# RWKV-7 and mLSTM mixer layer on eight cores: paired TensorE products, a pre-scaled output weight, input scaling on ScalarE, and another written order

### What is the reference?

```python
def mixer_layer(x, c, ...):
    ada_shift, ada_scale, ada_gate = jnp.split(jax.nn.silu(c) @ w_ada + b_ada, 3, axis=-1)
    h = rmsnorm(x, g_norm) * (1.0 + ada_scale[:, None]) + ada_shift[:, None]
    p = h @ w_in
    p_shift, z_a, qk_pre, v_b, o_b, i_b, f_b, z_b, gl_a, gl_b = split_cols(p, IN_SIZES)
    ps = p_shift + mu_shift * (prev - p_shift)
    r, k, v, wl, al = split_cols(ps, SHIFT_SIZES)
    y_a, S_T = rwkv7_mix(r, k, v, wl, al, S0, w_decay2, w0, w_iclr2, a0, k_k, k_a, r_k, ln_w, ln_b)
    out_a = (y_a * jax.nn.silu(z_a.astype(f32))).astype(x.dtype)
    qk = jax.nn.silu(conv)                    # conv: 4 taps over qk_pre
    logf = jax.nn.log_sigmoid((f_b + b_f).astype(f32))
    i_pre = (i_b + b_i).astype(f32)
    hb, C_T, n_T, m_T = mlstm_chunkwise(hds(q_b), hds(k_b), hds(v_b), i_pre, logf, C0, n0, m0)
    hb = head_rmsnorm(hb, gn_w.astype(f32), MLSTM_GN_EPS).reshape(B, T, D_B)
    out_b = (jax.nn.sigmoid(o_b.astype(f32)) * hb * jax.nn.silu(z_b.astype(f32))).astype(x.dtype)
    merged = jax.nn.sigmoid(gl_a) * (out_a @ w_up_a) + jax.nn.sigmoid(gl_b) * (out_b @ w_up_b)
    x = x + ada_gate[:, None] * (merged @ w_out)
    ...

def rwkv7_mix(...):
    w = w0.astype(f32) + jnp.tanh(wl) @ w_decay2.astype(f32)          # LoRA, 64 rows
    a = jax.nn.sigmoid(a0.astype(f32) + al @ w_iclr2.astype(f32))     # LoRA, 64 rows
    ...

def mlstm_chunkwise(...):
        s = jnp.einsum('bhtd,bhsd->bhts', qc, kc) * w_ts
        num = (jnp.einsum('bhts,bhsd->bhtd', s, vc)
               + w_in[..., None] * jnp.einsum('bhij,bhtj->bhti', C, qc))
        den = jnp.sum(s, axis=-1) + w_in * jnp.einsum('bhj,bhtj->bht', n, qc)
        h = num / jnp.maximum(jnp.abs(den), jnp.exp(-m_t))[..., None]
    ...
```

### What was edited?

The two LoRA products (`sg` and `aa`) become one stage that alternates between rows 0 to 63 and rows 64 to 127 of the array. The two 8-column gate products (`i`, `f`) alternate between array columns 0 and 32, and VectorE copies the `i` result out. The two score products of a chunk alternate between row halves. In numerator and denominator, the eight state products come first and the eight value products after them; before they took turns in twos. Four small float32 products with an identity become transposes. The scaling of the input by its norm moves from VectorE to ScalarE. The gate that multiplied every output block in PSUM is multiplied into W_out once, by GpSimd, in 8 blocks written to HBM (`wos`) while the first prompt step runs. The list `SECTION` is written anew.

```diff
+    k.wos = nc.dram_tensor("wos", [8, 128, 1024], BF16, kind="Internal").ap()
...
-norm:1 za:-1:1 md:-1:1 U:-2 T:-1:5 mf:-1:1 qk:0:1 og:0:0 A:0:0 L:-1:5 ii:0 mn:-1:1 H:-2 A:-1:1 A:-1:3 T:-1:6 L:0:1 mb:-1:1
-head:1:2 head:1:1 zb:0:0 head:1:0 L:0:2 og:0:1 A:-1:4 head:1:3 ct:0:1 A:1:0 mu:-1:1 qk:0:2 cm:0:1 W:-1 m4:-1:1 T:0:2 wl:1 L:1:1
-ix:0 v:0 L:0:3 ct:0:2 ig:0 cm:0:2 U:-1 rkv:1:0:0 A:0:1 L:1:2 qk:0:3 T:0:3 T:1:2 bon:0:1 Y:-2 L:0:4 sg:1:0 L:1:3 A:0:4 ct:0:3 id:0
-A:0:2 T:1:3 T:0:4 H:-1 L:0:5 zb:0:1 L:1:4 Y:-1 A:1:4 T:1:4 W:0 ip:0 T:0:5 sqy:-1:0 A:0:3 cm:0:3 m5:-1:1 rkv:1:0:1 A:1:3 T:1:5
-sqy:-1:1 var:-1:0 rkv:1:0:2 pre1:1:0 if2:0 T:0:6 L:1:5 var:-1:1 post2:-1:0 A:2:0 sq:1:0 gl:-1:0:0 mE:0:0:0 T:1:6 za:0:0 post2:-1:1
-mw:0:0 gl:-1:0:1 mS:0:0:0 mE:0:0:1 qk:1:0 mS:0:0:1 mk:0:0 aa:1:0 kk:1:0 tk:1:0 ep:1:0 ct:1:0 gl:-1:1:0 U:0 gl:-1:1:1 up:-1:0
-mn:0:0 A:1:2 pre2:1:0 mu:0:0 up:-1:1 A:2:2 gl:-1:2:1 mc:0:0 pre3:1:0 md:0:0 L:2:1 mf:0:0 H:0 rkv:1:1:1 rkv:1:1:2 sg:1:1 gl:-1:2:0
-pre1:1:1 sq:1:1 T:2:2 m4:0:0 rkv:1:1:0 L:2:2 bon:1:0 mE:0:1:0 aa:1:1 A:3:0 W:1 kk:1:1 mb:0:0 L:2:3 tk:1:1 mS:0:1:0 mk:0:1 up:-1:2
-L:3:1 U:1 T:2:3 pre2:1:1 Y:0 gl:-1:3:0 ep:1:1 gl:-1:3:1 T:2:4 mw:0:1 up:-1:3 A:1:1 L:3:2 L:2:4 T:3:2 A:2:3 A:2:4 mE:0:1:1 H:1
-L:3:3 L:2:5 T:2:5 T:3:3 mS:0:1:1 cm:1:0 out:-1:0 m5:0:0 A:2:1 out:-1:1 Y:1 A:3:2 W:2 T:2:6 T:3:4 pre3:1:1 fin:-1 mc:0:1 if:1 L:3:4
+norm:1 pre3:0:1 v:0 W:-2 if:0 md:-1:1 L:-1:5 og:0:0 ct:0:1 A:0:0 mn:-1:1 mf:-1:1 A:-2:1 ii:0 head:1:1 ix:0 Y:-3 U:-2 cm:0:1 T:-1:6
+ig:0 A:1:0 L:0:1 head:1:0 zb:0:0 A:-1:4 qk:0:2 id:0 A:-1:1 head:1:2 head:1:3 T:0:2 H:-2 mb:-1:1 og:0:1 L:0:2 ct:0:2 L:1:1 qk:0:3
+A:-2:3 mu:-1:1 W:-1 cm:0:2 A:-1:3 A:0:2 if2:0 A:1:2 wl:1 L:0:3 mE:0:0:1 ip:0 Y:-2 L:1:2 ct:0:3 U:-1 T:0:3 A:0:3 T:1:2 zb:0:1
+rkv:1:0:1 A:0:1 rkv:1:0:0 H:-1 Y:-1 T:0:4 L:0:4 sqy:-1:0 T:1:3 sg:1:0 A:0:4 L:1:3 A:1:3 pre1:1:0 cm:0:3 sqy:-1:1 mw:0:0 bon:0:1
+rkv:1:0:2 var:-1:0 m4:-1:1 A:1:4 L:0:5 W:0 T:0:5 var:-1:1 T:1:4 post2:-1:0 L:1:4 m5:-1:1 post2:-1:1 mE:0:0:0 gl:-1:0:1 sq:1:0
+gl:-1:0:0 A:1:1 mS:0:0 qk:1:0 T:0:6 mE:0:1:0 mk:0:0 L:1:5 T:1:5 A:2:0 gl:-1:1:0 gl:-1:1:1 up:-1:0 kk:1:0 A:2:2 U:0 up:-1:1 mn:0:0
+mc:0:0 T:1:6 L:2:1 gl:-1:2:0 A:3:0 H:0 tk:1:0 ep:1:0 gl:-1:2:1 ct:1:0 pre2:1:0 md:0:0 up:-1:2 L:3:1 mE:0:1:1 pre3:1:0 za:0:0 L:2:2
+W:1 T:2:2 Y:0 T:3:2 gl:-1:3:0 rkv:1:1:1 mu:0:0 L:2:3 L:3:2 mk:0:1 sg:1:1 sq:1:1 mf:0:0 mw:0:1 gl:-1:3:1 T:3:3 A:2:4 mS:0:1
+pre1:1:1 L:3:3 rkv:1:1:2 kk:1:1 T:2:3 cm:1:0 up:-1:3 T:3:4 mb:0:0 m4:0:0 za:0:1 rkv:1:1:0 L:2:4 tk:1:1 bon:1:0 T:2:4 pre2:1:1
+qk:1:1 U:1 L:3:4 out:-1:0 T:2:5 m5:0:0 L:2:5 out:-1:1 A:3:2 H:1 ep:1:1 mc:0:1 T:3:5 T:2:6 fin:-1
 """.split()
+
+
+WO_AT = (("norm", 0), ("norm", 0), ("rkv", 0, 0, 2), ("pre3", 0, 0), ("A", 0, 0), ("A", 0, 4), ("L", 0, 3), ("A", 1, 0), ("L", 1, 3))
...
+    at = 0
+    for i in range(9):
+        at = max(at, order.index(WO_AT[i])) + 1
+        order.insert(at, ("wo", i))
...
-        pe.wait_ge(*m.at("diag", "p", s, u))
+        pe.wait_ge(*m.at("nrm", s, u))
...
 def pe_P_sg(k, s, pr):
     pe, m, QA = k.nc.tensor, k.m, k.QA
     pe.wait_ge(*m.at("tw", "p", s))
-    pb = QA.fill(pe, "sg", s, pr)
+    sg = QA.fill(pe, "sg", s, pr)
+    aa = QA.fill(pe, "aa", s, pr)
     for b in range(2):
-        hp = 2 * pr + b
-        i = mm(pe, pb[:, b * 256:(b + 1) * 256], k.wlora[0:64, hp * 128:(hp + 1) * 128], k.ps12[0:64, :])
+        w = slice((2 * pr + b) * 128, (2 * pr + b + 1) * 128)
+        i = mm(pe, sg[:, b * 256:(b + 1) * 256], k.wlora[0:64, w], k.ps12[0:64, :])
+        j = mm(pe, aa[:, b * 256:(b + 1) * 256], k.wlora[64:128, w], k.ps12[64:128, :])
     i.then_inc(QA.full, 1)
-
-
-def pe_P_aa(k, s, pr):
-    pe, m, QA = k.nc.tensor, k.m, k.QA
-    pe.wait_ge(*m.at("tw", "p", s))
-    pb = QA.fill(pe, "aa", s, pr)
-    for b in range(2):
-        hp = 2 * pr + b
-        i = mm(pe, pb[:, b * 256:(b + 1) * 256], k.wlora[64:128, hp * 128:(hp + 1) * 128], k.ps12[64:128, :])
-    i.then_inc(QA.full, 1)
+    j.then_inc(QA.full, 1)
...
 def pe_P_if(k, s):
-    pe, m, QA, hT = k.nc.tensor, k.m, k.QA, k.hTp[s % 3]
+    pe, m, QA, QV, hT = k.nc.tensor, k.m, k.QA, k.QV, k.hTp[s % 3]
     if s == 0:
         pe.wait_ge(*m.at("wgl"))
     pe.wait_ge(*QA.emptied("hT", s, 3))
-    pb = QA.fill(pe, "f", s)
+    pf = QA.fill(pe, "f", s)
+    pi = QV.fill(pe, "i", s)
     for kk in range(8):
-        i = mm(pe, pb[0:8, 0:256], k.wg[:, kk, 8:16], hT[:, kk, :], start=kk == 0, stop=kk == 7)
+        i = mm(pe, pf[0:8, 0:256], k.wg[:, kk, 8:16], hT[:, kk, :], start=kk == 0, stop=kk == 7)
+        j = mm(pe, pi[32:40, 0:256], k.wg[:, kk, 0:8], hT[:, kk, :], start=kk == 0, stop=kk == 7)
     i.then_inc(QA.full, 1)
-
-
-def pe_P_ii(k, s):
-    pe, m, QV, hT = k.nc.tensor, k.m, k.QV, k.hTp[s % 3]
-    if s == 0:
-        pe.wait_ge(*m.at("wgl"))
-    pe.wait_ge(*k.QA.emptied("hT", s, 3))
-    pb = QV.fill(pe, "i", s)
-    for kk in range(8):
-        i = mm(pe, pb[0:8, 0:256], k.wg[:, kk, 0:8], hT[:, kk, :], start=kk == 0, stop=kk == 7)
-    i.then_inc(QV.full, 1)
+    j.then_inc(QV.full, 1)
...
-        mm(pe, pb[:, m_ * 16:m_ * 16 + 8], k.ga8[:, m_ * 128:(m_ + 1) * 128], i8[:])
-        mm(pe, pb[:, m_ * 16 + 8:m_ * 16 + 16], k.gx8[:, 512 + m_ * 128:640 + m_ * 128], i8[:])
+        pe.transpose(pb[:, m_ * 16:m_ * 16 + 8], k.ga8[:, m_ * 128:(m_ + 1) * 128], i8[:])
+        pe.transpose(pb[:, m_ * 16 + 8:m_ * 16 + 16], k.gx8[:, 512 + m_ * 128:640 + m_ * 128], i8[:])
...
-def pe_P_mS(k, s, m_, e):
+def pe_P_mS(k, s, m_):
     pe, m, QV = k.nc.tensor, k.m, k.QV
     t = slice(m_ * 128, (m_ + 1) * 128)
     pe.wait_ge(*m.at("PQK", s, 3))
-    pb = v4(QV.fill(pe, "S", s, m_, e))
+    pb = [v4(QV.fill(pe, "S", s, m_, e)) for e in range(2)]
     for hp in range(4):
-        i = mm(pe, pb[:, hp, :], k.QKp[sl_(e), 4 + hp, t], k.QKp[sl_(e), hp, t])
+        i, j = (mm(pe, pb[e][:, hp, :], k.QKp[sl_(e), 4 + hp, t], k.QKp[sl_(e), hp, t]) for e in range(2))
     i.then_inc(QV.full, 1)
+    j.then_inc(QV.full, 1)
...
     pb = v4(QA.fill(pe, "num", s, m_))
     for hp in range(4):
-        by_head(pe, lambda r: pb[r, hp, :], lambda r: k.Cb[r, hp, 0:64], lambda r: k.qs[r, hp, :], start=True, stop=False)
+        by_head(pe, lambda r: pb[r, hp, :], lambda r: k.Cb[r, hp, 0:64], lambda r: k.qs[r, hp, :], start=hp == 0, stop=False)
+    for hp in range(4):
         for e in range(2):
             i = mm(pe, pb[sl_(e), hp, :], vx[:, m_, 2 * hp + e, 0:64], k.PTp[e][:, hp, :], start=False, stop=True)
     i.then_inc(QA.full, 1)
...
     pb = v4(QA.fill(pe, "den", s, m_))
     for hp in range(4):
-        by_head(pe, lambda r: pb[r, hp, :], lambda r: k.Cb[r, hp, 64:65].to_broadcast([64, 64]), lambda r: k.qs[r, hp, :], start=True, stop=False)
+        by_head(pe, lambda r: pb[r, hp, :], lambda r: k.Cb[r, hp, 64:65].to_broadcast([64, 64]), lambda r: k.qs[r, hp, :], start=hp == 0, stop=False)
+    for hp in range(4):
         for e in range(2):
             i = mm(pe, pb[sl_(e), hp, :], k.ones64[:], k.PTp[e][:, hp, :], start=False, stop=True)
     i.then_inc(QA.full, 1)
...
+    for u in range(2):
+        act_f(act, k.xh[u][:], k.xh[u][:], AF.Identity, scale=k.rsp[:, 2 * s + u:2 * s + u + 1]).then_inc(*A.put("nrm", s, u))
...
-def act_P_aa(k, s, pr):
-    act, m, A, QA = k.nc.scalar, k.m, k.A, k.QA
-    if s or pr:
-        act.wait_ge(*m.at("PKHb", *((s, 0) if pr else (s - 1, 1))))
     pb = v2(QA.take(act))
     for b in range(2):
         hp = 2 * pr + b
...
-def dve_P_norm(k, s):
-    v, m, V, QA = k.nc.vector, k.m, k.V, k.QA
-    for u in range(2):
-        v.wait_ge(*m.at("Prs", s, 1))
-        ts(v, k.xh[u][:], k.xh[u][:], k.rsp[:, 2 * s + u:2 * s + u + 1]).then_inc(*V.put("diag", "p", s, u))
...
+def dve_P_if(k, s):
+    v, V, QV = k.nc.vector, k.V, k.QV
+    pb = QV.take(v)
+    cp(v, k.iraw[:], pb[32:40, 0:256]).then_inc(*V.frees(QV))
...
-        tt(v, pb, pb, k.gate_p[:, hs], ALU.mult).then_inc(*V.put())
-        v.wait_ge(*V.last)
         v.wait_ge(*m.at(f"xt{u}", s))
...
+def pool_P_wo(k, i):
+
+    g, m, G = k.nc.gpsimd, k.m, k.G
+    if i:
+        j = i - 1
+        g.wait_ge(*m.at("wol", j))
+        if j > 1:
+            g.wait_ge(*m.at("wos", j - 2))
+        tt(g, k.wo16[j % 2][:].rearrange("p (k n) -> p k n", n=128), k.wo32[j % 2][:].rearrange("p (k n) -> p k n", n=128),
+           k.gate_p[:, 128 * j:128 * j + 128].unsqueeze(1).to_broadcast([128, 8, 128]), ALU.mult).then_inc(*G.put())
+        g.wait_ge(*G.last)
+        g.dma_start(out=k.wos[j], in_=k.wo16[j % 2][:]).then_inc(*m.dma("wos", j))
+    if i < 8:
+        g.dma_start(out=k.wo32[i % 2][:], in_=k.wblk_in[61 + i]).then_inc(*m.dma("wol", i))
...
+        if b0 >= 61:
+            sp.wait_ge(*m.at("wos", 7))
+        src = k.wos[b0 - 61:b0 - 61 + n] if b0 >= 61 else k.wblk[b0:b0 + n]
         sp.dma_start(out=k.wr[j % NW][:, 0:n, :, :].rearrange("p b k n -> p b (k n)"),
-                     in_=k.wblk[b0:b0 + n].rearrange("b p c -> p b c")).then_inc(*m.dma(f"wr{j % NW}", j))
```

(31 more changed lines are left out.)

### What did one profiled run look like?

The page is one execution under the profiler, slowest core; times in us unless marked ns, Lnnn a source line. Parts: engine busy times, 40 slices in busy tenths (PEclk is TensorE's granted clock), DMA queues, the critical chain, the costliest instruction groups (busy, mean ns, idle before and its releaser), DMA issues.

```text
span 1453.1 us, 45136 instructions; the slowest of 8 cores (1437.0 to 1453.1 us)
## 1 busy us (share of the span) xinstructions
PE 1179.6 (81%) x16264; PEld 946.2 (65%) x16264; DVE 945.8 (65%) x1896; ACT 778.6 (54%) x1583; POOL 196.3 (14%) x323
## 2 busy tenths in 40 slices
PE   7892466556543689999999989999999999999986
PEld 7892345435431467777777777777777777777765
DVE  0011146355543478888878888888888888888664
ACT  1000021321231687877777678678678777767452
POOL 0010014224400002020020001002002002002000
PEclk9965675656568889999999999999999999998988
DMA  8999626544314744255656475475566554654555
GB/s 214 216 211 154 151 73 87 109 103 88 117 39 153 252 133 138 70 184 181 199 188 186 140 238 175 152 248 160 152 208 194 175 188 157 184 193 138 174 155 189
DMA packets 134833, 234.90 MB, mean 162 GB/s; under 512 B 43002, under 2 KB 44347, under 8 KB 134060
## 3 DMA queue, kind: packets, MB, share of 16 engines
q1 hardware_dynamic: 130720, 210.68, 47.2%
q0 software_dynamic: 1152, 18.12, 8.7%
q10 hardware_dynamic: 2748, 3.21, 0.9%
HBM read 236.37 MB, written 31.85 MB: 185 GB/s over the span
## 4 chain that ended last, share of the span: by engine, by line
PE 61%; DVE 12%; DMA 10%; issue 7%; ACT 6%; SPq 2%; POOL 1%; DVEq 0%; ACTq 0%; POOLq 0%
PE pv L184 39%; PE pa L184 21%; DMA sb_stg<-wblk 3%; DMA sb_wr<-wblk 3%; DMA sb_wf<-w_ada 2%; DVE sb_nd L166 2%; SPq L1597 1%; ACT L193 1%; DMA y<-sb_xp 1%; DVE sb_xp L176 1%; DMA sb_XY<-n 1%; ACT sb_junk L193 1%; DVE pv L166 0%; POOL sb_Hn L166 0%; PE pa L1777 0%
## 5 line engine op out<-in xcount | busy, mean ns | idle before, releaser
L184 PE MATMUL pv<-sb_hTp,sb_wr 128*128 128x256 bf16 x1680 | 205.2, 277 | 6.2 <-ACT sb_hTp L193 1.9
L184 PEld LDWEIGHTS pv<-sb_hTp,sb_wr 128*128 128x128 bf16 x1680 | 160.9, 99 | 33.0 <-issue 9.7
L184 PE MATMUL pa<-sb_hTp,sb_wr 128*128 128x256 bf16 x1456 | 178.7, 278 | 3.3 <-DMA sb_wr<-wblk 3.2
L184 PEld LDWEIGHTS pa<-sb_hTp,sb_wr 128*128 128x128 bf16 x1456 | 140.4, 100 | 26.4 <-issue 6.0
L193 ACT ACT_TABLE_LOAD x78 | 100.1, 1283 | 38.8 <-PE pa L184 21.1
L176 DVE SCALAR_TENSOR_TENSOR sb_acc<-sb_QKr,sb_pconv,sb_acc 128x256 f32<-128x256 f32 x192 | 84.5, 481 | 12.5 <-ACT sb_acc L193 1.8
L184 PE MATMUL pv<-sb_sT,sb_wf 128*128 128x17 f32 x384 | 79.5, 366 | 6.8 <-DMA sb_wf<-w_ada 6.1
L184 PEld LDWEIGHTS pv<-sb_sT,sb_wf 128*128 128x128 f32 x384 | 79.2, 321 | 7.1 <-issue 7.1
L166 DVE TENSOR_TENSOR sb_TT<-sb_TT,pv 128x256 bf16<-128x256 bf16 x128 | 53.9, 421 | 31.7 <-PE pv L184 11.5
L193 ACT ACTIVATE sb_NN<-pa 128x512 bf16<-128x512 f32 (+1 forms) x110 | 59.4, 547 | 9.9 <-PE pa L184 9.9
L184 PE MATMUL pv<-sb_wr,sb_mg 128*128 128x256 bf16 x512 | 59.7, 276 | 3.5 <-DVE sb_mg L166 2.0
(11 more groups left out here) (565 smaller groups left out, 2921.3 us busy)
## 6 DMA issues: line engine op xcount, KB each, us to landing
sb_wr<-wblk SPq DMA_DIRECT2D x272, 512.0 KB, 4.6
wblk<-wblk_in POOLq DMA_DIRECT2D x34, 512.0 KB, 11.6
sb_stg<-wblk SPq DMA_DIRECT2D x34, 512.0 KB, 6.8
sb_wf<-w_ada SPq DMA_DIRECT2D x24, 512.0 KB, 9.8
sb_xh<-xall SPq DMA_DIRECT2D x16, 512.0 KB, 6.0
sb_xp<-xall SPq DMA_DIRECT2D x16, 512.0 KB, 5.1
y<-sb_xp SPq DMA_DIRECT2D x16, 512.0 KB, 2.8
sb_HsR<-S SPq DMA_DIRECT2D x8, 256.0 KB, 14.0
```

The costliest lines, as they stand in the source:

```text
L184: return pe.matmul(out, lhsT=lhsT, rhs=rhs, start=start, stop=stop, skip_group_check=True)
```

### How long did it take before?

| | |
|---|---|
| median of 3 runs | 1461.27 us (1460.99 to 1465.43) |
| profiled execution, its own time | 1454.11 us |
| its span, slowest core | 1453.1 us (cores 1437.0 to 1453.1) |
| mean granted TensorE clock, by core | 0.875 to 0.888 |
| TensorE busy | 1179.6 us, 81% |
| VectorE busy | 945.8 us, 65% |
| ScalarE busy | 778.6 us, 54% |
| GpSimd busy | 196.3 us, 14% |
| chain that ended last | TensorE 61%, VectorE 12%, DMA 10% |

### What happened to the run time?

New time over old: 1.0527, so slower.

The changed kernel takes 1538.95 us (median; 1535.94 to 1541.87) against 1461.13 us for the kernel before on the same chip: ratio 1.0527, 95% interval 1.0496 to 1.0559. It is 78 us slower, where 1425 us was forecast. The profiled execution took 1538.95 us too. In a few executions of these kernels one half of the chip ran at a lower granted clock; the ratios leave them out, and so does the time of 1464.6 us given in experiment 5.

What follows compares the result with a forecast made beforehand. TensorE was taken to bound the prompt part. Savings of 22, 13, 8, 6 and 6 us make 55 us, of which two thirds, some 37 us, were counted, giving 1425 us, range 1402 to 1448.

Steps and rivals of the forecast that it cites:

- TensorE bounds the prompt, so its time counts: Prompt part: TensorE busy 95.83 us of 100 from 720 to 820 us, so only TensorE time taken out counts.
- The saved products, put at 55 us: TensorE over eight prompt steps: five groups of paired, reordered or transposed products together save 55 us.
- A numerator or denominator: First TensorE term: a group of 16 products takes 1.41 us, 0.7 us saved, times 32 groups: 22 us.
- Two LoRA stages: Second TensorE term: 32 stages of 1.13 us, 36 us; halves overlap for only part, 13 us saved.
- Two gate groups: Third TensorE term: 128 8-column gate products take 16.6 us, of which half goes, 8 us.
- two score groups: Fourth TensorE term: 128 score products q·k take 12.8 us, of which half goes, 6 us.
- the small products of a step: Fifth TensorE term: small float32 products with an identity, about 6 of 12.8 us saved.
- Two thirds realised: Whole kernel: of the 55 us saved on TensorE, two thirds, some 37 us, come through as time.
- ScalarE's 16 more passes: ScalarE gets 16 more passes over 1024 elements; a reason why not all is realised, with no size of its own.
- 1 or 2 us at the start: GpSimd's eight extra products, off the path but in its queue, may cost 1 or 2 us at the start.
- moves every wait: The new written order moves every wait; a reason why not all is realised, with no size of its own.
- The rival that I named: Row halves do not overlap, and two PSUM buffers claimed at once idle TensorE 5 us more per step: about 1475 us; slower 0.05.

Runs made afterwards that it cites:

- experiment 5: The changed kernel with the old list and without GpSimd's weight products (VectorE multiplies the gate in PSUM); pairing and scaling on ScalarE stay: 1464.6 us, ratio 1.0026.

### Why was the prediction wrong?

The main cause of the slowdown is the new written order of the stages. Put alone on the kernel before, it took 1525.9 us instead of 1461 (ratio 1.0454); taken out of the change, with all else left, it gave back 56 of the 78 us (1483.4 us). The other 22 us are about what the rest adds up to, measured piece by piece in the old list: the paired products won 16 us, the input scaling on ScalarE lost 20 and GpSimd's weight products lost 19.

**TensorE bounds the prompt, so its time counts: right for the kernel before, not for the changed one.** TensorE was busy 95.3% from 720 to 1220 us, which is 110.0 us of a step of 115.4. In the changed kernel it is busy 86.2%, 107.2 us of 124.4. Its work shrank by 2.8 us per step and its idle time grew from 5.4 to 17.2 us.

**The saved products, put at 55 us: right.** In the kernel with the paired products alone, each group is measured here from its start to the start of what follows it (720 to 1220 us, median). A numerator or denominator fell from 1.40 to 0.69 us, 23 us over 32 groups where 22 were forecast. Two LoRA stages of 1.06 us became one of 1.07, 17 us where 13 were forecast: the row halves overlap fully and not for part. Two gate groups of 0.97 us became one of 0.97 (8 us, 8 forecast), two score groups of 0.33 one of 0.33 (5 us, 6 forecast), and the small products of a step went from 0.92 to 0.27 us (5 us, 6 forecast). Together that is 58 us, or 7.2 us per step. The Trainium skill, "TensorEngine Tiling (Array Packing)", Key Properties, says that a change of tiling mode drains TensorE; the group of 16 products, 1.41 us when it changed shape every two products and 0.68 us when it changes once, agrees.

**"Two thirds realised": this step failed first, before the list.** With the paired products alone the kernel took 1444.9 us, 16 us less and not 37. TensorE's busy time per step fell by 3.9 us (110.0 to 106.1), not by 7.2. Most of the difference is the granted clock, which fell from 0.99 to 0.95 (means of five windows of 100 us): the projections, which nothing changed, took 326.2 us for 2624 products against 318.8 for 2625, 2.4% more each, and 2.4% of 106 us is 2.5 us. The last 0.8 us stay open. And TensorE's idle time grew by 3.0 us per step. So 7.2 us saved became 0.9 us of a step (115.4 to 114.5 in the profiled executions, whose spans differ by 5 us where the medians differ by 16).

**ScalarE's 16 more passes, named but not priced: wrong size.** I took them for part of the third that is lost. Putting the scaling on ScalarE, with the paired products and the old list, moved the kernel from 1444.9 to 1464.6 us, 20 us. Each pass takes 1.14 us there against 0.75 on VectorE, and it stands in the queue that empties PSUM; a wait of TensorE for ScalarE's `sb_den` grew from 4.2 to 13.8 us in all.

**GpSimd's weight products, "1 or 2 us at the start": wrong size.** They cost 19 us with the old list (1464.6 to 1483.4 us) and 3 with the new one, which is within the noise. GpSimd works its queue in order, and in the changed kernel it waits 4.2 to 5.3 us for its own load three times, ahead of small pieces that others need. With the old list TensorE stood 20.1 us, once, for the gate chain of GpSimd that came behind; with the new one VectorE's convolution stood up to 12.7 us for one, and the second step's scan of the running maximum came 23 us later. There the later steps are 3.2 us shorter with the weight products than without; that fits the gate that VectorE no longer applies, but was not taken apart.

**The new list, "moves every wait": this is the step that made the forecast fall on the wrong side.** I counted it inside a third of 55 us, as if waits moved were waits of the same size. It cost 9.3 us per step (115.4 to 124.7 when put alone): TensorE's idle time rose from 5.4 to 13.1 us per step (89.5% busy of 124.7), its busy time from 110.0 to 111.6 us. The rival that I named wanted two things: row halves that do not overlap, and paired stages that claim two PSUM buffers at once. The halves do overlap, and the list alone brings the idle time with no paired stage in it. How the 9.3 us split over the places where TensorE waits stays open; the largest are waits for ScalarE to empty a buffer (`sb_gt`, 17.2 us of the 660 from 640 to 1300 us), and ScalarE in turn waited 26.7 us there for VectorE's convolution, against 3.5 us in the kernel before.

How an order can cost so much is shown by one stage moved on its own. With the fourth convolution nine places later in the changed kernel's list, the kernel took 1594.6 us: ScalarE stood 5.41 us in front of that convolution's tanh, an eviction stood behind it, and TensorE waited up to 5.6 us for the buffer, once per step. That the new list's cost sits in one wait is refuted for the one tried: with the norm moved ahead of the final norm, TensorE's wait for `sb_vx` went from 11.9 to 1.4 us, and the kernel took 1534.6 us, 4 us less and within the noise. Which placements make up the 9 us per step stays open.

### What carries over to other kernels?

A hand-written order shared by in-order engines is part of the tuning of the durations it was made for: so change durations and order one at a time, and time each alone. When the bounding engine is 95% busy and the next ones 83 and 75%, taking work off it is worth what the others allow, here about a quarter of it (16 of 58 us). Work put "off the path" on an engine that also frees buffers (ScalarE) or patches small edges (GpSimd) is on the path of whatever stands behind it in that queue; a wait for one's own load belongs where nothing stands behind.

### What did the runs show of the hardware that was not expected?

**A wait of TensorE can be paid again in its clock.** In the changed kernel TensorE did almost nothing from 1001.5 to 1004.5 us, waiting for ScalarE. The windows around it (granted clock in the third column from the end):

```profile
996.00:1001.50 5.50, 5.28 (x82) 4.31 (x75) 4.98 (x9) 4.30 (x10) 2.34 (x4) 1.00 0.73 217
1001.50:1004.50 3.00, 0.19 (x4) 0.00 (x0) 2.97 (x6) 2.91 (x5) 0.00 (x0) 1.00 0.76 303
1005.70:1008.80 3.10, 3.10 (x18) 2.17 (x16) 1.75 (x4) 0.87 (x3) 0.00 (x0) 0.55 0.72 287
1019.40:1023.00 3.60, 3.60 (x51) 2.88 (x52) 1.75 (x4) 2.06 (x5) 0.19 (x1) 1.00 0.32 80
```

```profile
1005.69 3.27 PE L184 MATMUL pa<-sb_hTp,sb_wr 128*128 128x256 bf16 x16
...
1019.64 1.92 PE L184 MATMUL pa<-sb_hTp,sb_wr 128*128 128x256 bf16 x16
```

After the wait the clock was 0.55, close to the lower of its two levels (1.2 of 2.4 GHz), and the same 16 products took 3.27 instead of 1.92 us: 2.9 us of waiting cost 1.35 us more. With the norm moved ahead of the final norm the same wait was 0.57 us, and the products behind it took their 1.92 us:

```profile
1003.72 1.92 PE L184 MATMUL pa<-sb_hTp,sb_wr 128*128 128x256 bf16 x16
```

In the changed kernel 11 of 98 such groups of 16 (640 to 1300 us) took over 2.2 us, and each stood behind a wait of 1 us or more; but more groups behind such a wait kept their 1.9 us. In the kernel with the paired products alone 9 of 101 were slow with no such wait ahead, so waits are not the only thing that lowers the clock; what else does stays open. The mean granted clock of the cores fell from 0.875 to 0.888 before to 0.848 to 0.866 in the changed kernel, and to 0.827 to 0.847 in the slowest variant (the fourth convolution moved, 1594.6 us). The Trainium skill, "TensorE: Matmul & The Clock Gate", What's actually happening, says that the clock follows how busy TensorE has been recently; these rows agree.

**GpSimd slows VectorE's operations on two SBUF inputs.** The six convolution products, two SBUF inputs each, took 2.85 us undisturbed (longest single one of 192 in the kernel before: 489 ns) and 5.33 us beside GpSimd's chain (longest in the changed kernel: 1423 ns); the sum over the kernel rose from 84.5 to 110.9 us. With the new list alone, on the kernel before, it was 110.5 us, and with the old list in the change 85.8 us, so it comes with the placement. In the kernel with the fourth convolution moved, VectorE's operations that read PSUM ran beside the same chain and stayed at 0.42 and 0.68 us. The Trainium skill, "GPSIMD Engine Reference", Specifications, lists GpSimd's SBUF interfaces as shared with VectorE, with contention for instructions that have two SBUF inputs; the trace agrees. What this costs in time was not isolated.
